# Sample rows of a hybrid decoder step: where the retention state is loaded, and when the first residual addition runs

### What is the reference?

```
# sample rows: 8 heads of 64, state (8 samples, 8 heads, 64, 64)
ret_new = exp(lg) * state + k^T v
ret_o   = q . ret_new                      # summed over the 64 rows of the state
# dilated attention of each sample over three patterns of the cached keys and values
for window, dil in ((128, 1), (512, 4), (2048, 16)):
    s  = q . k_all[positions n, n - dil, n - 2 dil, ...]
    pr = softmax(s);  o = pr . v_all[the same positions]
att_o = the three o, weighted by their denominators
m  = concat(head_norm(ret_o) * silu(g), att_o) @ W_out
h1 = LN1(alpha * h + m)                    # prompt rows too: 8 tiles of 128 rows
```

### What does the change do?

The eight transfers of the state and its tables become a function, `load_state()`, which is called behind `load_v(1)` in the step of sample 6. The order of SP's queue is then: keys 0, keys 1, `OWN`, keys 2, 3, 4, values 0, keys 5, 6, values 1, the state and its tables, keys 7, values 2 to 7. On VectorE `add(0)` stands ahead of sample 2, where it stood ahead of sample 3; `add(1)` and `add(2)` stay ahead of samples 5 and 7. Nothing else is changed: the transfers, their sizes and all waits are the same.

```diff
                     sp.dma_start(OWN[:R8], c_own).then_inc(tab_in, 16)
-                    for half in range(2):
-                        r = slice(half * R8, (half + 1) * R8)
-                        d = slice(half * E // 2, (half + 1) * E // 2)
-                        sp.dma_start(GAM[r], c_gsample, allow_slow_non_contiguous=True).then_inc(ss_in, 16)
...
+                    def load_state():
+                        for half in range(2):
+                            r = slice(half * R8, (half + 1) * R8)
+                            d = slice(half * E // 2, (half + 1) * E // 2)
+                            sp.dma_start(GAM[r], c_gsample, allow_slow_non_contiguous=True).then_inc(ss_in, 16)
+                            sp.dma_start(ROW[r], scratch.rearrange("j b (h e) -> (b h) j e", e=E)).then_inc(row_in, 16)
+                            sp.dma_start(QKH[r], scratch[0:2].rearrange("j b (h e) -> (b h) j e", e=E)[:, :, d]).then_inc(ss_in, 16)
+                            sp.dma_start(SS[r], state_ret.rearrange("a b h d e -> (a b h) d e")[:, d]).then_inc(ss_in, 16)
+
                     for b in range(2, NB):
                         load_k(b)
                         if b == 4:
                             load_v(0)
                         if b == 6:
                             load_v(1)
+                            load_state()
...
                     for b in range(NB):
-                        if b in (3, 5, 7):
-                            add((b - 3) // 2)
+                        if b in (2, 5, 7):
+                            add((0, 1, 2)[(b - 2) // 2])
```

More of the change, by code:

```diff
@@ L1069, in _ @@
                     sp.dma_start(OWN[:R8], c_own).then_inc(tab_in, 16)
-                    for half in range(2):
-                        r = slice(half * R8, (half + 1) * R8)
-                        d = slice(half * E // 2, (half + 1) * E // 2)
-                        sp.dma_start(GAM[r], c_gsample, allow_slow_non_contiguous=True).then_inc(ss_in, 16)
-                        sp.dma_start(ROW[r], scratch.rearrange("j b (h e) -> (b h) j e", e=E)).then_inc(row_in, 16)
-                        sp.dma_start(QKH[r], scratch[0:2].rearrange("j b (h e) -> (b h) j e", e=E)[:, :, d]).then_inc(ss_in, 16)
-                        sp.dma_start(SS[r], state_ret.rearrange("a b h d e -> (a b h) d e")[:, d]).then_inc(ss_in, 16)
+                    def load_state():
[6 more added lines that the diff above has]
+                            sp.dma_start(SS[r], state_ret.rearrange("a b h d e -> (a b h) d e")[:, d]).then_inc(ss_in, 16)
                     for b in range(2, NB):
```

### What did one profiled run look like?

How to read it: one execution, slowest core, us unless ns; L and a number is a source line. 1 busy time by engine, 2 the same in 40 slices (tenths; PEclk the granted TensorE clock), 3 DMA queues, 4 the chain that set the end, 5 groups by cost and what they waited for, 6 DMA issues and landing times. The chain is left out here.

```text
span 1562.3 us, 24517 instructions
## 1 busy us (share of the span) xinstructions
PE 1436.7 (92%) x8964; PEld 810.6 (52%) x8964; DVE 800.6 (51%) x1611; ACT 457.7 (29%) x743; POOL 265.9 (17%) x330
## 2 busy tenths in 40 slices
PE   1599999969999958999998999999999999999986
PEld 1355555545555533344544666456654566546643
DVE  6656766637567648167533445125541355413547
ACT  2321221127556630022111443004440144302322
POOL 3400101123333305012210110001110011100026
PEclk9999999979999978999999999999999999999998
DMA  7101010026687778341005122012120122101002
GB/s 207 57 27 42 18 50 28 14 60 123 120 156 144 149 164 244 128 148 59 11 1 147 49 78 81 0 40 74 59 69 0 40 81 81 40 0 41 14 14 101
DMA packets 184281, 115.64 MB, mean 74 GB/s; under 512 B 83239, under 2 KB 168055, under 8 KB 183943
## 3 DMA queue, kind: packets, MB, share of 16 engines
q1 hardware_dynamic: 184207, 114.66, 28.3%
HBM read 85.79 MB, written 10.15 MB: 61 GB/s over the span
## 5 line engine op out<-in xcount | busy, mean ns | idle before, releaser
L1647 PE MATMUL PS<-all_HT,all_WS 128*128 128x344 f16 x3168 | 465.1, 310 | 6.5 <-POOLq L73 4.8
L1647 PEld LDWEIGHTS PS<-all_HT,all_WS 128*128 128x128 f16 x3168 | 310.5, 98 | 161.7 <-issue 8.4
L441 PE MATMUL PS<-all_WS,all_HT 128*128 (+3 forms) x864 | 194.4, 382 | 3.8 <-POOLq L73 3.8
L1657 PE MATMUL PS<-all_WS,ffn_HG 128*128 128x512 f16 x608 | 182.3, 379 | 3.6 <-POOL ffn_HG L1807 1.9
L1807 POOL TENSOR_TENSOR ffn_HG<-ffn_PRD,ffn_HG 128x1032 f32 (+1 forms) x22 | 47.2, 2146 | 660.0 <-ACT ffn_HG L1779 660.0
L1767 ACT ACTIVATE ffn_C<-PS,all_CW,all_CWS 128x1032 f32<-128x1032 f32 x44 | 53.1, 1206 | 362.0 <-PE PS L1647 362.0
L784 PE MATMUL PS<-all_WS,all_HT 128*128 128x384 f16 (+1 forms) x864 | 149.2, 330 | 2.9 <-POOLq L73 2.9
L441 PEld LDWEIGHTS PS<-all_WS,all_HT 128*128 128x128 f16 (+1 forms) x864 | 83.7, 97 | 101.3 <-POOLq L73 3.9
L1657 PE MATMUL PS<-ffn_WD,ffn_HG 128*128 128x512 f16 x304 | 115.2, 379 | 0.0
L784 PEld LDWEIGHTS PS<-all_WS,all_HT 128*128 128x128 f16 (+1 forms) x864 | 81.6, 98 | 61.5 <-POOLq L73 3.2
L1657 PEld LDWEIGHTS PS<-all_WS,ffn_HG 128*128 (+1 forms) x608 | 59.4, 98 | 76.9 <-issue 6.0
(11 more groups left out here) (210 smaller groups left out, 1862.9 us busy)
## 6 DMA issues: line engine op xcount, KB each, us to landing
ffn_SU<-in_w_up SPq DMA_DIRECT2D x42, 512.0 KB, 5.0
ffn_SD<-in_w_down SPq DMA_DIRECT2D x22, 512.0 KB, 3.5
all_STG<-in_w_in SPq DMA_DIRECT2D x32, 256.0 KB, 3.2
all_STG<-in_w_in SPq DMA_DIRECT2D x32, 192.0 KB, 3.0
samples_KC<-in_cache_k_win SPq DMA_DIRECT2D x24, 256.0 KB, 3.9
all_HRES<-in_x_prompt SPq DMA_DIRECT2D x8, 512.0 KB, 4.9
out<-attention_QKV SPq DMA_DIRECT2D x64, 64.0 KB, 1.7
all_STG<-in_w_out SPq DMA_DIRECT2D x8, 512.0 KB, 4.0
```

Source lines behind the costliest of these rows:

```text
L441: mm = nc.tensor.matmul(Z(s)[:n], HT[:, a, k, s * P:s * P + n], WS[:, slot, b, k, :], start=(k == 0 and (a, b) == (0, 0)), stop=(k == KD - ...
L1647: mm = nc.tensor.matmul(U(x)[:, third], UW[:, u, a, k, x * P:(x + 1) * P], HT[:, b, k, third * T3:(third + 1) * T3], start=(k == 0 and (a, ...
L1657: mm = nc.tensor.matmul(DB[u][:rows, half], HG[:, a, l, ds(t * P, rows)], WD[b][:, l, half * 512:(half + 1) * 512], start=(l == 0 and (a, ...
```

### How long did it take before?

| | |
|---|---|
| median of 3 runs | 1564.14 us |
| profiled execution, its own time | 1564.13 us |
| its span from first to last instruction | 1562.3 us |
| mean granted TensorE clock | 0.976 |
| TensorE busy | 1436.7 us (92%) |
| VectorE busy | 800.6 us (51%) |
| ScalarE busy | 457.7 us (29%) |
| GpSimd busy | 265.9 us (17%) |

### What was expected?

The samples stage's delay reaches the end one for one, with VectorE and TensorE arriving 0.2 us apart. Last reduction 0.6 us earlier and half clock +2.5 give +1.9 on 1564.13: 1566.0 us, range 1562.2 to 1570.2.

### What happened to the run time?

The kernel needs nearly the same time, 0.26% more.

The changed kernel takes 1566.78 us (median of 8 runs, 1564.89 to 1571.32) against 1563.77 us (8 runs beside it). The ratio is 1.0026, with a 95% interval of 1.0013 to 1.0038: slower by 4.1 us, between 2.0 and 5.9. The two medians themselves lie 3.0 us apart, inside that interval.

The account below looks back on a forecast made before the run.

Parts of the forecast that it names:

- The queue: SP's key and state loads: samples 2 to 6 earlier, state landing at 617.8, last reduction 0.6 us earlier.
- The wait on TensorE: Ahead of the turning of the scores: TensorE idle from 615.8 to 625.2, 9.4 us.
- The clock: TensorE work behind its new wait runs at half clock: +2.5 us, bounds 0 and 2.5 + 1.
- Arm C: VectorE's softmax chain, L1149 held by GpSimd's L1110: ends at 632.2, covered by 1.3 us by TensorE's half product.
- Arm B: GpSimd's chain from state landing to sums and `PBD` clear: 18.8 us to the sums, `weigh(0)` +0.9 us, hidden by 1.0.
- rival 1: GpSimd sets the end, `weigh(0)` waiting for the clear behind the half sums: about 1569.0 us, chance 0.28.
- arm A: VectorE's last reduction to TensorE's `weigh(0)`: reduction 0.6 us earlier, slow clock +2.5, `weigh(0)` at 639.3, +1.9 us.
- Rivals 2 and 3: State lands early at 613.5, about 1561.2 us, chance 0.11; TensorE's stall simply goes, 1556.8 us, chance 0.03.
- The addition: First residual addition on VectorE, 1.21 us, moved to where VectorE waits for keys anyway: costs nothing.

Follow-up runs that it names:

- the last experiment: Kernel before with the state behind the third sample's keys, additions ahead of indices 2, 4 and 6, fifth output product's halves around the scores' turning: 1556.07 us, ratio 0.9958.
- the fifth experiment: Kernel before with additions ahead of indices 2, 4 and 6 and the fifth output product's halves around the scores' turning: 1556.66 us, ratio 0.9963.

### Why was the prediction right, point by point?

Forecast were +1.9 us, a change of less than 0.2%; measured are +4.1 us (2.0 to 5.9), just over the bound of 3.1 us, so not the outcome to which I had given most (0.55) but the slower one (0.35); the interval leaves either open. The median, 1566.78, is 0.8 us from the forecast 1566.0 and well inside the range. The mechanism held; the sum was 1.2 us short in the stage.

- **The queue.** From the stage's start I had the products of samples 2, 4, 5 and 6 at 16.1, 25.0, 29.8 and 34.0 us; they came at 15.8, 24.9, 30.0 and 34.7. The state began to be issued at 30.5 (30.0), GpSimd took it at 44.2 (43.8), and the eighth product came at 46.5 (46.0). The last reduction gained 0.2 us instead of 0.6. One load time of 7.2 us, from the one load that was seen late, was enough, but partly by luck: the loads of samples 4 to 6 took 7.4, 8.8 and 8.0 us from the start of their issue, and sample 3 came at 19.4 us, 0.9 ahead of the forecast, as its load took less than 6.5.
- **The wait on TensorE** was 7.1, not 9.4 us: the first products began at half clock here (44.53 us for 192 matmuls, against 20.80 + 20.80 at full clock). That lies inside the wait and costs nothing.
- **The clock.** +2.5 was forecast. The half product cost 2.42 more (7.76 against 5.34), and the turning of the scores ahead of it 0.33 (0.85 against 0.52), which I had not counted.
- **Arm C** failed as a size, "covered by 1.3 us". I had held L1152, but not L1162 behind it in the same chain, which took 2.39 instead of 0.41 us. The chain ended 0.5 us after its cover. That the two are waits is shown by the run that moved them. Together: -0.2 + 2.4 + 0.3 + 0.5 = 3.0 of the 3.1 us.
- **Arm B**, rival 1, did not decide. The chain took 19.2 us (18.8 forecast), and VectorE's copies began 1.7 us before `weigh(0)`. Reading the 23.4 us of before as work plus turns with VectorE was right. That it was close is shown by the runs that took arm A away (the state behind the eighth keys, both halves around the turning): both then wait for GpSimd.
- **Rivals 2 and 3** did not occur: the state landed 0.4 us later than forecast, not 4 us earlier, and k7 came behind it.
- **The addition** was put at nothing when moved with the loads, and the two runs that split the change say so.

The stage's 3.1 us are read from one execution of each kernel; the interval of the runs' 4.1 us holds them, and whether the 1 us between is anything is open.

By the Trainium skill (TensorE: Matmul & The Clock Gate, "The HAM clock gate") the array is throttled when it has idled and is released by sustained work. The traces agree: 0.50 behind the wait after, and in the last experiment, where TensorE does not wait, a granted clock of 1.00 over 578.6 to 662 us, behind a first stretch at half.

### What carries over to other kernels?

A wait on the busiest engine is worth only what the next joint of the engines leaves of it: here VectorE arrived 0.2 us behind TensorE, and a load that is moved later in one in-order queue takes its stall and its consumers' chain along. Before work is moved into a wait, ask what that work was covering where it stood. What gained in the runs was product work on both sides of the joint, together with earlier additions; that a shorter chain up to the joint adds to it was seen in one profiled execution and not in the medians.

### What did the runs show of the hardware?

- Some instructions of VectorE and GpSimd exclude each other until one has ended, and not only with two tensor inputs on VectorE: L1162 has one tensor input and a scalar for each partition (64x385, float32) and took 2.39 us beside GpSimd, 0.41 without. The same scaling on ScalarE took 0.62 us beside it. Other VectorE instructions are not held: beside GpSimd's L1113 the reduction L1149 took 1.75 us, and beside L1115 the addition L1138, with one input in PSUM, took 1.22, both as without.
- The same GpSimd instruction (128x2048) took 3.62 us with no key product beside it and 5.01 with one.
- The stretch at half clock outlasts the wait: in the changed kernel it reached 5.3 us into the work that followed.
- A shorter wait cost too: behind the 2.96 us of the fifth experiment the clock fell some 0.9 us after TensorE had gone back to work and stood at half until 629.2, so 24 matmuls took 7.03 us instead of 5.34.
